# Linear attention chain laid beside its projections, RWKV projections in order of use

**Profiler page.** The page is one execution under the profiler, slowest core; times in us unless marked ns, Lnnn a source line. Parts: engine busy times, 40 slices in busy tenths (PEclk is TensorE's granted clock), DMA queues, the critical chain, the costliest instruction groups (busy, mean ns, idle before and its releaser), DMA issues.

```text
span 2370.9 us, 29065 instructions
## 1 busy us (share of the span) xinstructions
PE 1998.7 (84%) x12678; PEld 1051.9 (44%) x12678; DVE 761.7 (32%) x1490; ACT 248.4 (10%) x427; POOL 21.2 (1%) x20
## 2 busy tenths in 40 slices
PE   8768677667776667879999897699999999899988
PEld 4658574322222214547777564433434323233322
DVE  1666663333333325631233364201101211121112
ACT  1221210111111110520100001000000000000000
POOL 0000000000000000000000021000000000000000
PEclk9888787787778878999999999699999999999999
DMA  6210004799999994223433200699999999999996
GB/s 249 76 71 3 2 3 178 301 431 431 431 430 430 431 393 179 107 93 138 169 150 130 83 1 1 259 429 428 389 405 405 397 430 430 431 427 430 430 430 253
DMA packets 50984, 645.15 MB, mean 272 GB/s; under 512 B 8193, under 2 KB 10497, under 8 KB 12065
## 3 DMA queue, kind: packets, MB, share of 16 engines
q1 hardware_dynamic: 50848, 643.17, 64.8%
HBM read 642.10 MB, written 1.05 MB: 271 GB/s over the span
## 4 chain that ended last, share of the span: by engine, by line
PE 72%; DVE 11%; DMA 11%; issue 4%; ACT 2%; DVEq 0%; SPq 0%; POOLq 0%; POOL 0%; ACTq 0%
PE ps L773 70%; DMA slot<-in_moe_w_up 10%; DVE xn L2006 1%; PE ps L1316 1%; DVE hT L2010 1%; DVE xn L2047 1%; DVE sca L2006 1%; DVE dense_part L3023 1%; DVE hT L2006 0%; PE ps L782 0%; DVE x_sb L2013 0%; DVE BK L2006 0%; PE ps L1447 0%; PE ps L922 0%; DVE xn L2010 0%
## 5 line engine op out<-in xcount | busy, mean ns | idle before, releaser
L773 PE MATMUL ps<-slot,xgT 128*32 128x512 f32 (+2 forms) x2368 | 407.5, 671 | 76.9 <-issue 37.2
L773 PE MATMUL ps<-hT,slot 128*128 128x256 f32 (+2 forms) x1536 | 317.9, 369 | 2.9 <-DVE hT L2010 2.9
L773 PEld LDWEIGHTS ps<-hT,slot 128*128 128x128 f32 (+2 forms) x1536 | 275.7, 186 | 46.7 <-issue 4.6
L773 PEld LDWEIGHTS ps<-slot,xgT 128*32 128x32 f32 (+2 forms) x2368 | 130.3, 132 | 345.6 <-issue 325.6
L773 PE MATMUL ps<-slot,xgh 128*64 128x512 f32 x1120 | 257.1, 601 | 4.8 <-DVE x_sb L2013 2.2
L773 PE MATMUL ps<-slot,hTs 128*64 128x512 f32 (+2 forms) x1232 | 253.5, 596 | 0.9 <-DVE hTs L2542 0.9
L773 PEld LDWEIGHTS ps<-slot,hTs 128*64 128x64 f32 (+2 forms) x1232 | 80.4, 132 | 166.6 <-issue 166.6
L773 PE MATMUL ps<-slot,hT 128*128 128x512 f32 (+1 forms) x320 | 141.0, 601 | 4.1 <-ACT hT L1744 2.3
L773 PEld LDWEIGHTS ps<-slot,xgh 128*64 128x64 f32 x1120 | 77.2, 138 | 147.2 <-issue 137.3
L2006 DVE TENSOR_TENSOR hsb<-ps,sgx 64x512 f32<-64x512 f32 (+2 forms) x56 | 38.8, 693 | 232.8 <-ACT sgx L1744 141.9
L773 PE MATMUL ps<-slot,hTq 128*32 128x512 f32 x512 | 91.4, 847 | 25.9 <-issue 25.4
(11 more groups left out here) (369 smaller groups left out, 1707.5 us busy)
## 6 DMA issues: line engine op xcount, KB each, us to landing
slot<-in_moe_w_gate SPq DMA_DIRECT2D x88, 2048.0 KB, 15.4
slot<-in_moe_w_up SPq DMA_DIRECT2D x88, 2048.0 KB, 17.1
slot<-in_moe_w_down SPq DMA_DIRECT2D x88, 2048.0 KB, 19.2
slot<-in_dffn_w_gate SPq DMA_DIRECT2D x7, 2048.0 KB, 7.7
slot<-in_dffn_w_up SPq DMA_DIRECT2D x7, 2048.0 KB, 12.5
slot<-in_dffn_w_down SPq DMA_DIRECT2D x7, 2048.0 KB, 7.8
slot<-in_w_in_tiles SPq DMA_DIRECT2D x6, 2048.0 KB, 8.6
slot<-in_att_w_in SPq DMA_DIRECT2D x3, 2048.0 KB, 11.9
```

Source lines behind the costliest of these rows:

```text
L773: return nc.tensor.matmul(o, l, r, start=start, stop=stop)
```

**Timings so far.**

| | before |
| --- | --- |
| median of 3 runs | 2373.68 us |
| profiled execution | 2372.68 us |
| its span | 2370.9 us |
| PE busy | 1998.7 us (84%) |
| DVE busy | 761.7 us (32%) |
| ACT busy | 248.4 us (10%) |
| mean granted clock of TensorE | 0.908 |
| data moved by DMA | 645.15 MB, mean 272 GB/s |

**Task.**

```python
h = rmsnorm(x, ln1_w[l])
p = h @ w_in[l]
y_rw = rwkv7_mixer(p[..., :RWKV_COLS], ...)
y_gla = gla_mixer(p[..., RWKV_COLS:], ...)
x = x + concatenate([y_rw, y_gla]) @ w_out[l]
...
def rwkv7_mixer(p, mu, ...):
    p = p + mu * (centred_shift(p) - p)
    r, k, v, wl_f, wl_b, al_f, al_b, gl = _split(p, RWKV_SPLITS)
    w = stack([decay(w0_f, wl_f, w2_f), decay(w0_b, wl_b, w2_b)])   # tanh(wl) @ w2
    a = sigmoid(stack([a0_f + al_f @ a2_f, a0_b + al_b @ a2_b]))
    g = sigmoid(gl) @ g2
    kk = heads(k * k_k); kk = kk / maximum(sqrt(sum(kk * kk)), 1e-12)
    k_dir = k * (1.0 + (a - 1.0) * k_a);  b = kk * heads(a)
    y = rwkv7_bidir_scan(rh, heads(w), heads(k_dir), vh, kk, b)
    ...
def gla_mixer(p, ...):
    q, k, v, gl_f, gl_b, og = _split(p, GLA_SPLITS)
    g_f = log_sigmoid(gl_f @ gw2_f + gb_f) / 16      # g_b likewise
    o = gla_chunked(q, k, v, g_f) + flip(gla_chunked(flip(q), ...))
    return rmsnorm_per_head(o) * norm_w * silu(og)
```

**Modification.** The narrow gate is loaded and projected first, and the gate's chain on ScalarE and VectorE then has the second score item and the value projection beside it. The output-gate projection moves into the loop of the local outputs. The RWKV items are projected in the order 6, 2, 3, 0, 1, 4, 5, 7 (low-rank inputs, keys, queries r, values, gate), on the other ring of banks. ScalarE, not VectorE, copies them out, into two raw buffers. The low-rank rates of the first direction, the key norm and the first direction's preparation are placed between the items, and the shifts of items 5 and 7 behind rw_ops. The transposes of V stand behind the first direction's. kds and Vt get memory of their own, g2 lies in a raw buffer and is loaded after the shifts, and the tiles of the stage are laid out in another order. The diff is cut to its core; the other hunks are the order of the tiles' allocation, semaphores and blank lines.

```diff
-        Vt = hT[:, 0:4, :].rearrange("p a b -> p (a b)").rearrange("p (t w) -> p t w", t=TT)
-        kds = hT[:, 4:8, :]
...
+        kds = sb("kds", [P, 4, T], stack=rw)
+        Vt = sb("Vt", [P, TT, W], stack=rw)
...
+        raw = sb("raw", [P, 2, 2, T + 2], stack=rw)
+        g2 = raw[:, 0].rearrange("p a b -> p (a b)")[:, 0:W]
+        both = xn[:, 0, 0:2 * T].rearrange("p (a b) -> p a b", a=2)
...
-            + [("rw_p", 8), ("kk", 2)]
+            + [("kk", 2)]
...
                ("moe", 4), ("route2", 1), ("rank2", 1)])
         S_ = Ring(psum[4:8], s_filled, s_emptied, [
-            ("gl_qk", 2), ("gl_v", 2), ("gl_g", 1), ("gl_og", 2), ("gl0_kt", 1), ("gl1_kt", 1),
-            ("vt", 2)]
-            + [(f"rw{d}_{n}", c) for d in range(DIRS) for n, c in (("lora", 4), ("tr", 6), ("v", 2), ("tam", 4), ("h", 2))]
+            ("gl_g", 1), ("gl_qk", 2), ("gl_v", 2), ("gl0_kt", 1), ("gl1_kt", 1), ("gl_og", 2),
+            ("rw_k", 3), ("rw0_lora", 4), ("rw_rest", 5), ("rw0_tr", 6), ("vt", 2), ("rw0_v", 2), ("rw0_tam", 4), ("rw0_h", 2)]
...
-        for n, i in (("g0", 0), ("g1", 1), ("g2", 2), ("g3", 0), ("r0", 1), ("r1", 2), ("r2", 0), ("r3", 1),
+        for n, i in (("g2", 2), ("g0", 0), ("g1", 1), ("r3", 2), ("g3", 0), ("r1", 1), ("r0", 0), ("r2", 1),
...
+        RW_ORDER = (6, 2, 3, 0, 1, 4, 5, 7)
+        def rw_item(i):
+            return S_.at["rw_k"] + i if i < 3 else S_.at["rw_rest"] + i - 3
...
+            load("g2", a["w_in_gate"])
             load("g0", win(0))
+            sp.dma_start(gw2[:], a["gw2"]).then_inc(tables_in, 16)
             load("g1", win(1))
             sp.dma_start(con[:, P:NCONST], a["con"][:, P:NCONST]).then_inc(tables_in, 16)
-            sp.dma_start(gw2[:], a["gw2"]).then_inc(tables_in, 16)
-            load("g2", a["w_in_gate"])
             sp.dma_start(rows[:], a["rows"].partition_broadcast(P)).then_inc(rows_in, 16)
+            load("r3", a["w_in_rest"], S_, S_.at["gl_g"])
             load("g3", win(2), S_, S_.at["gl_qk"] + 1)
-            load("r0", win(3), S_, S_.at["gl_v"] + 1)
-            load("r1", win(4), S_, S_.at["gl_g"])
-            load("r2", win(5), S_, S_.at["gl_og"] + 1)
+            load("r1", win(4), S_, S_.at["gl_v"] + 1)
+            load("r0", win(3), S_, S_.at["gl_og"] + 1)
             sp.wait_ge(mixed, 1)
             sp.dma_start(w2[:], a["w2"]).then_inc(lora_in, 16)
             sp.dma_start(a2[:], a["a2"]).then_inc(lora_in, 16)
-            sp.dma_start(g2[:], a["rw_g2"][0]).then_inc(lora_in, 16)
-            load("r3", a["w_in_rest"], V, V.at["rw_p"] + 1)
-            load("o0", a["w_out"][0], V, V.at["rw_p"] + 3)
-            load("o1", a["w_out"][1], V, V.at["rw_p"] + 5)
+            load("r2", win(5), S_, rw_item(2))
+            load("o0", a["w_out"][0], S_, rw_item(7))
+            load("o1", a["w_out"][1])
+            sp.wait_ge(shifted, 8)
+            sp.dma_start(g2, a["rw_g2"][0]).then_inc(gate_in, 16)
...
-            w = arrived(pe, "g0")
-            for j in range(2):
+            w = arrived(pe, "g2")
+            project_T(S_.claim(pe, S_.at["gl_g"])[0:32, 0:T], w, 0, 32).then_inc(S_.filled, 1)
+            def gla_scores(j):
+                w = arrived(pe, "g0")
                 b = S_.claim(pe, S_.at["gl_qk"] + j)
                 for k in range(2):
                     last = project_T(b[:, k * T:k * T + T], w, (2 * j + k) * P)
                 last.then_inc(S_.filled, 1)
-            w = arrived(pe, "g1")
-            for t in range(TT):
-                project(S_.claim(pe, S_.at["gl_v"] + t)[:, :], w, t, 0, 512).then_inc(S_.filled, 1)
-            w = arrived(pe, "g2")
-            project_T(S_.claim(pe, S_.at["gl_g"])[0:32, 0:T], w, 0, 32).then_inc(S_.filled, 1)
-            w = arrived(pe, "g3")
-            for t in range(TT):
-                project(S_.claim(pe, S_.at["gl_og"] + t)[:, :], w, t, 0, 512).then_inc(S_.filled, 1)
+            gla_scores(0)
             S_.landed(pe, S_.at["gl_g"])
             pe.wait_ge(tables_in, 32)
             for d in range(DIRS):
...
+            gla_scores(1)
+            w = arrived(pe, "g1")
+            for t in range(TT):
+                project(S_.claim(pe, S_.at["gl_v"] + t)[:, :], w, t, 0, 512).then_inc(S_.filled, 1)
...
+            w = arrived(pe, "g3")
             for d in range(DIRS):
+                project(S_.claim(pe, S_.at["gl_og"] + d)[:, :], w, d, 0, 512).then_inc(S_.filled, 1)
...
-            for j in range(8):
+            def rw_project(i):
+                j = RW_ORDER[i]
                 w = arrived(pe, f"r{j // 2}")
-                b = V.claim(pe, V.at["rw_p"] + j)
+                b = S_.claim(pe, rw_item(i))
                 for k in range(2):
                     c = 2 * j + k
                     if c < 15:
                         last = project_T(b[:, k * T:k * T + T], w, (c % 4) * P)
-                last.then_inc(V.filled, 1)
-            pe.wait_ge(shifted, 8)
-            for t in range(TT):
-                b = S_.claim(pe, S_.at["vt"] + t)
-                for k in range(4):
-                    last = nc.tensor.transpose(b[:, k * P:k * P + P], pT[:, 8 + k, t * P:t * P + P], ident)
                 last.then_inc(S_.filled, 1)
-            pe.wait_ge(kk_sq, 1)
-            for j in range(2):
-                b = V.claim(pe, V.at["kk"] + j)
-                for k in range(2):
-                    last = mm(b[:, k * T:k * T + T], cst("headones"), kds[:, 2 * j + k, :])
-                last.then_inc(V.filled, 1)
-            pe.wait_ge(lora_in, 48)
-            pe.wait_ge(lora_act, 2)
-            for d in range(DIRS):
-                order = list(range(NCH))[::1 - 2 * d]
+            def lora(d):
                 lo = 64 * d
                 for i, (wt, src) in enumerate(((w2, 12), (a2, 13))):
                     for j in range(2):
...
+            for i in range(3):
+                rw_project(i)
+            pe.wait_ge(lora_in, 32)
+            pe.wait_ge(lora_act, 1)
+            lora(0)
+            rw_project(3)
+            pe.wait_ge(kk_sq, 1)
+            for j in range(2):
+                b = V.claim(pe, V.at["kk"] + j)
+                for k in range(2):
+                    last = mm(b[:, k * T:k * T + T], cst("headones"), BK[:, 0, 2 * j + k, :])
+                last.then_inc(V.filled, 1)
+            for i in range(4, 8):
+                rw_project(i)
+            for d in range(DIRS):
+                order = list(range(NCH))[::1 - 2 * d]
+                if d:
+                    lora(d)
                 pe.wait_ge(rw_ops, d + 1)
...
+                if d == 0:
+                    pe.wait_ge(shifted, 8)
+                    for t in range(TT):
+                        b = S_.claim(pe, S_.at["vt"] + t)
+                        for k in range(4):
+                            last = nc.tensor.transpose(b[:, k * P:k * P + P], pT[:, 8 + k, t * P:t * P + P], ident)
                         last.then_inc(S_.filled, 1)
                 def products(n, t, i):
...
+            pe.wait_ge(gate_in, 16)
+            pe.wait_ge(lora_act, 2)
...
-            for j in range(2):
+            def gla_scores(j):
                 empty(S_.at["gl_qk"] + j, (qkT[:, 2 * j:2 * j + 2, :].rearrange("p a b -> p (a b)"), whole,
                                            0.125 if j == 0 else 1.0))
-            for t in range(TT):
-                empty(S_.at["gl_v"] + t, (Vg[:, t, :], whole, 1.0))
             empty(S_.at["gl_g"], (glT[:, :], lambda b: b[0:32, 0:T], 1.0))
-            for t in range(TT):
-                b = S_.take(act, S_.at["gl_og"] + t)
-                f(ogs[:, t, :], b[:, :], ACT.Silu).then_inc(S_.emptied, 1)
+            gla_scores(0)
             V.landed(act, V.at["gl_z"] + 1)
             own(f(ge[:, :, :], gz[:, :, :], ACT.Abs))
             own.settle()
             own(f(ge[:, :, :], ge[:, :, :], ACT.Exp, scale=-1.0))
             own.settle()
             f(ge[:, :, :], ge[:, :, :], ACT.Ln, bias=1.0).then_inc(gl_val, 1)
+            gla_scores(1)
             for d in range(DIRS):
                 end = 0 if d else CH - 1
                 cend = gc[:, d].rearrange("p k (c s) -> p (k c) s", s=CH)[:, :, end]
-                flat = gc[:, d].rearrange("p a b -> p (a b)")
+                along_d = gc[:, d].rearrange("p a b -> p (a b)")
                 act.wait_ge(gl_arg, d + 1)
...
-            act.wait_ge(shifted, 8)
-            f(pT[:, 12, :], pT[:, 12, :], ACT.Tanh).then_inc(lora_act, 1)
-            f(pT[:, 14, :], pT[:, 14, :], ACT.Sigmoid).then_inc(lora_act, 1)
-            for t in range(TT):
-                empty(S_.at["vt"] + t, (Vt[:, t, :], whole, 1.0))
-            root("kk", sca[:, 2, :], sca[:, 2, :])
-            for d in range(DIRS):
+            def rw_raw(i):
+                m = 2 if RW_ORDER[i] < 7 else 1
+                if i < 2:
+                    act.wait_ge(raw_clear, 1)
+                else:
+                    act.wait_ge(shifted, i - 1)
+                b = S_.take(act, rw_item(i))
```

(119 more changed lines are left out.)

**Effect.** New time over old: 0.9854, so faster.

The changed kernel takes 2338.93 us (median of 4 runs, 2338.00 to 2340.37) against 2373.66 us for the kernel before (4 runs): ratio 0.9854, 95% interval 0.9842 to 0.9866, so 34.7 us less. The profiled execution took 2338.00 us.

What follows compares the result with a forecast made beforehand. TensorE's work to the fifth RWKV item, then VectorE's chain, was taken as the bound: 76.5 + 34 + 6 + 30 = 146.5 us against 181.3, less 1 to 2 given back; net about 33.5, so 2340 us, range 2332 to 2350.

Steps and rivals of the forecast that it cites:

- The gate preparation disappears behind projections: Linear attention's opening: the 14.9 us gate wait is hidden behind the second score item and value projection; opening ends at 47.6 us.
- When the attention ends: Attention's end: 47.6 + 13.9 for the third projection + 15 for small matmuls, about 76.5 us instead of 95.6.
- Five items, rates and key sums up to the start of VectorE's chain: RWKV projections after the attention: five items take 34 us, rates and kk sums 6, ending near 116.5 us.
- VectorE's chain from there: RWKV preparation on VectorE: copy, shifts, reciprocal, product and preparation take 30 us, to 146.5 against 181.3; TensorE's remaining 17 fit beneath.
- What is given back behind that point: Behind the first direction's start: value transposes that now stand there give back 1 to 2 us.
- All that follows only starts earlier: Direction loops, output projection and weight-bound expert stages keep their work and start earlier; net about 33.5 us.
- The way to a slower kernel: Late reordered weight loads, or clock 0.77 over the 130 us stretch costing 39 us, about 2379 us; slower given 0.02.
- The clock as a rival cause: Gap-filling run's rival: the lowered clock after the gap is most of the attention's 21 us, 2362 us or less; no chance given.

**Why the prediction was right, and which term was mis-sized.**

The main cause of the 34.7 us: TensorE and VectorE had taken turns where neither needed the other's last result, and the change laid VectorE's two preparations beside projections that had to be made anyway. With the linear-attention order put back alone the kernel took 2360.76 us, 21.8 more than the changed kernel; with the RWKV preparation put back alone it took 2354.64 us, 15.7 more; with both put back 2373.84 us, against 2373.58 for the kernel before beside it.

- **The gate preparation disappears behind projections.** Forecast: the wait for the gates, put at 14.9 us, is hidden, and the output-gate projection covers the local scores and states. Right: the last state matmul of the attention started at 74.5 us, before at 94.5 us, and TensorE was busy for 59.86 of the 60 us from 15 to 75. The wait itself was 14.0 us; matmuls for the gates still ran in the first 0.8 us of the stretch.
- **When the attention ends: the mis-sized term.** The prediction put its small matmuls at 15 us and so the end at 76.5 us. They took about 12: from 48.6 to 74.8 us are 26.2 us, of which the output-gate projection is 14.1. The 15 came from 16.5 us measured partly at a lowered clock, and 1.9 of tail. Three things were off in it. The clock's part was underrated: going from 18.4 to 15 allows 3.4 us for it, but without the gap ahead of them transposes, scores and chunk sums ran in 6.8 us instead of 11.3, so 4.5 us. The 16.5 held 0.8 us of the gates' matmuls. And the tail was 1.1 us, as the attention of the kernel before ended at 94.8 us and not at 95.6. Put right, (16.5 - 0.8) + 1.1 - 4.5 = 12.3 us. The 0.8 us belong to the opening, which the forecast ended at 47.6 us and which ended at 48.6. Since the end before was also put 0.8 us too late, the gain to this point was 20.0 us against 19 forecast.
- **Five items, rates and key sums up to the start of VectorE's chain.** These are the work up to the item whose result starts VectorE's last preparation. Forecast 116.5 us, measured 115.1. The length from the attention's end was 40.3 us against 40 forecast.
- **VectorE's chain from there.** Forecast 30 us, measured 29.5 us, from 115.2 to 144.7: one reciprocal of 1024 elements a partition is 6.56 us of it, and the preparation of the direction from its scans to its last product 16.6 us. It sets the time at which the direction starts; TensorE's three remaining items (115.1 to 132.4 us) lie under it, and TensorE then waits 12.3 us.
- **What is given back behind that point.** Forecast 1 to 2 us, measured 1.9: V's transposes (1.20) and 24 transposes that took 5.38 us instead of 4.69.
- **All that follows only starts earlier.** Right: the output projection's stretch moved by 34.5 us, the time by 34.7. Forecast was 33.5, 1.2 too few.
- **The way to a slower kernel did not come.** It was that reordered weight loads land late, or that the longer unbroken stretch gets a lower clock. No wait of TensorE up to 160 us was for a weight load. The granted clock was 1.00 over the unbroken stretch from 15 to 115 us; from 75 to 145 us it was 0.94, with the 12.3 us wait, in which TensorE idles, at 0.69.
- **The clock as a rival cause.** Thirty matmuls of 256 columns without use, put in the gap of the kernel before, brought it to 2369.25 us, 4.3 us less, and the granted clock behind the gap from 0.64 and 0.85 to 1.00. So the clock is worth about a fifth of the attention's gain. The rest is waiting that is gone, 14.0 us for the gates and 1.6 for the local outputs. The Trainium skill says in "TensorE: Matmul & The Clock Gate", Part 1, that the throttled state is the default and that activity releases it; these windows agree that activity releases it.
- **The other parts of the change.** The re-laid buffers, the other ring of banks, the order of the RWKV projections and the copies moved from VectorE to ScalarE carried no time of their own that can be measured: with these alone the kernel took 0.9996 of the time of the kernel before (0.9987 to 1.0006). They may be what makes room for the overlap, as the queries, keys and V need memory while the projections still read their input; that was not tried apart.

**What to carry to other kernels.**

Where two engines take turns, list for each wait what independent work the waiting engine still has ahead of it, and order the projections by when their consumers need them, not by index. The order pays only when the preparation is moved beside the projections as well: alone, it changed nothing here. The sum can then be made from the trace: add up TensorE's work to the last item that the other engine's chain needs, then that chain, and compare with TensorE's remaining items. Take matmul times from a stretch at full clock when the gap ahead of them is about to vanish.

**What the runs showed of the hardware that was not expected.**

A kernel can get faster with more matmuls. Thirty with no use, put into a wait of TensorE, saved 4.3 us (0.997 to 0.999 of the time), since the transposes, scores and chunk sums behind the gap ran at 275 to 287 ns a record instead of 366 to 438.

The clock also differed between two executions of the same work. The 64 matmul records that finish the first direction's outputs and make the next direction's rates took 5.78 us in the changed kernel and 9.71 in the profiled run with the attention's order put back, the slowest of its four runs, where the granted clock fell to 0.68 and then 0.50. In the kernel before and with both orders put back it was 5.78 as well. Chain of waits, first the changed kernel, then the other:

```profile
211.85 5.78 PE ps L785 x64
```

```profile
233.43 9.71 PE ps L785 x64
```

Windows of the latter:

```profile
233.00:238.00 5.00, 4.57 (x53) 4.08 (x54) 2.08 (x5) 0.00 (x0) 0.00 (x0) 0.68 0.01 3
238.00:243.00 5.00, 5.00 (x13) 3.46 (x11) 0.00 (x0) 2.51 (x6) 0.00 (x0) 0.50 0.00 0
```

This stretch is worth 3.9 us. Whether such stretches make up the 9 us between runs of that kernel was not measured.

The very first projections differ too. In three of the profiles (one or both orders put back) 7 records of 256 columns started from 15 to 18 us, at 634 to 657 ns each, where the kernel before and the changed one had 13 and 14, at 387 and 381 ns. The opening got longer by 1.6 to 2.3 us; here first the kernel before, then the one with both orders put back:

```profile
15.12 46.39 PE ps L773 x148
```

```profile
15.12 48.50 PE ps L785 x148
```

The profile's clock column read 1.00 there in all of them, so it does not show the clock as the cause, and the cause stays open. In each of the three the profiled run was the slowest or next to slowest of its kernel.

The reciprocal took 6553 ns for 1024 elements a partition, a product of the same size 1224 ns, so the reciprocal took 5.4 times as long. In the changed kernel it stands on the chain of waits in full. The Trainium skill says in "VectorE: DVE Perf Modes", section "First, the fixed hardware budget", that the reciprocal is an iterated divide; no run here shows what goes on inside the instruction.
